# Channel copies ahead of the exponentials, and two embedding tiles moved into the routing tail

### What does this kernel compute?

```python
hp = rms_norm(x, ln_ple[i])                                   # after the experts
ple_gate = jax.nn.sigmoid(jnp.einsum('bsd,de->bse', hp, w_ple_gate[i]))
ple = jnp.einsum('bsp,pd->bsd', p[i], w_ple_proj[i])          # p: 1024 x 256, projection: 256 x 1024
x = x + ple_gate * ple
return rms_norm(x, ln_final)
...
# gated_deltanet, for each chunk of tokens
decay = jnp.exp(jnp.where(incl, gc[..., :, None] - gc[..., None, :], -jnp.inf))
kk = jnp.einsum('bhnid,bhnjd->bhnij', k, k)
lower = jnp.where(strict, beta[..., None] * kk * decay, 0.0)
```

### What was edited?

Two things change. In the front stage ScalarE's copy of a channel tile moves from behind the second exponential of a pair of chunks to ahead of the first. In the routing stage the p rows of tiles 0 and 1 are transposed and projected, and kept in `e_first`, the buffer that held `squares` (the squares now use that buffer under its new name, up to the last tile). For this the projection weights are loaded in one transfer after the last tile, not in two; TensorE waits for them and for p ahead of the last tile's routing; and the last tile's routing follows a ScalarE copy of the transposed p. GpSimd issues the gather of the second pair's rows in the routing stage too, no longer at the head of the expert stage. Behind the experts, tiles 2 to 7 are left, with their semaphore counts shifted by `EARLY = 2`.

```diff
@@ -375,10 +375,10 @@
                     act.activation(y_sb[:, s], ps[s][:], ACT.Copy).then_inc(ch_copied, 1)
 
                 for c in range(NT):
+                    if c % 2 == 0:
+                        copy_channels(NQKV + c // 2)
                     act.wait_ge(diff_done, c + 1)
                     act.activation(dec[:, c % 2], dec[:, c % 2], ACT.Exp).then_inc(exp_done, 1)
-                    if c % 2:
-                        copy_channels(NQKV + c // 2)
                 for ct in range(NQKV + NT // 2, NCT):
                     copy_channels(ct)
                 for t in range(NT):
...
@@ -1021,8 +1022,10 @@
         m_g, m_1, m_2 = S["m_g"], S["m_1"], S["m_2"]
         v, rc_ok, hot_ok, rank_done, rank_ok, slot_ok, cnt_done, tab_done = (sem(n) for n in (
             "rt_v", "rc_ok", "r_hot_ok", "rank_done", "rank_ok", "slot_ok", "cnt_done", "tab_done"))
+        ep_done, epT_ok, ee_done, ee_ok = (sem(n) for n in ("ep_done", "epT_ok", "ee_done", "ee_ok"))
         PT = PLE // P
-        p_all, w_p = S["p_all"], S["w_p"]
+        p_all, w_p, e_first = S["p_all"], S["w_p"], S["e_first"]
+        pT = z_sb[:, 0].rearrange("p (t k n) -> p t k n", t=EARLY, k=PT)
         half = lambda x, h: x[:, h * 512:(h + 1) * 512]
         far_ok = sem("far_ok")
         const_ok = sem("o_const")
@@ -1056,9 +1059,8 @@
                         sp.wait_ge(x_ok, t + 1)
                         load_rows(t + 2, t % 2)
                     if t == NT - 1:
-                        for k in range(PT):
-                            sp.wait_ge(mm_done, NT - 1 + k)
-                            sp.dma_start(w_p[:, k, :], A["w_ple_proj"][0].rearrange("(p k) c -> p k c", k=PT)[:, k, :]).then_inc(S["p_in"], 16)
+                        sp.wait_ge(mm_done, NT)
+                        sp.dma_start(w_p, A["w_ple_proj"][0].rearrange("(p k) c -> p k c", k=PT)).then_inc(S["p_in"], 16)
                         sp.wait_ge(x_ok, NT)
                         sp.dma_start(p_all, A["p"][0, 0].rearrange("(t p) c -> p t c", p=P)).then_inc(S["p_in"], 16)
                         for s in range(2):
@@ -1123,11 +1125,12 @@
                 for s in range(2):
                     pool.wait_ge(h_out[s], 16 * (NT // 2 + 1))
                 pool.wait_ge(S["tab_ok"], 1)
-                pool.tensor_copy(S["token_at"][:, 0:1], tab[:, 1, 0:1]).then_inc(S["token_ok"], 1)
-                pool.wait_ge(S["token_ok"], 1)
-                pool.indirect_dma_start(out=h_sb[:, 0, :], out_offset=None, in_=S["h_d"],
-                                        in_offset=bass.IndirectOffsetOnAxis(ap=S["token_at"][:, 0:1].bitcast(U32), axis=0),
-                                        bounds_check=SEQ - 1, oob_is_err=False).then_inc(S["xg_in"][0], 16)
+                for s in range(2):
+                    pool.tensor_copy(S["token_at"][:, s:s + 1], tab[:, 1, s:s + 1]).then_inc(S["token_ok"], 1)
+                    pool.wait_ge(S["token_ok"], s + 1)
+                    pool.indirect_dma_start(out=h_sb[:, s, :], out_offset=None, in_=S["h_d"],
+                                            in_offset=bass.IndirectOffsetOnAxis(ap=S["token_at"][:, s:s + 1].bitcast(U32), axis=0),
+                                            bounds_check=SEQ - 1, oob_is_err=False).then_inc(S["xg_in"][s], 16)
 
             @block.scalar
             def _(act):
@@ -1171,7 +1174,16 @@
                 act.wait_ge(gs_sum, 1)
                 for t in range(NT):
                     step(t, t % 2, t // 2, t == 0, t == NT - 1)
+                def copy_e(t, h):
+                    act.wait_ge(ee_done, 2 * t + h + 1)
+                    act.activation(half(e_first[:, t], h), p_x[:, h, :], ACT.Copy).then_inc(ee_ok, 1)
+
+                act.wait_ge(ep_done, 1)
+                act.activation(pT.rearrange("p t k n -> p (t k n)"), p_m[:, 0:EARLY * PT, :].rearrange("p k n -> p (k n)"), ACT.Copy).then_inc(epT_ok, 1)
                 h_copy(NT - 1)
+                for t in range(EARLY):
+                    for h in range(2):
+                        copy_e(t, h)
 
             @block.vector
             def _(dve):
@@ -1395,13 +1407,34 @@
                 turn_g(0, True)
                 for t in range(NT):
                     step(t, t % 2, t // 2, t == 0, t == NT - 1)
+                def turn_p():
+                    for t in range(EARLY):
+                        for k in range(PT):
+                            last = pe.transpose(p_m[:, PT * t + k, :], p_all[:, t, k::PT], ident[:])
+                    last.then_inc(ep_done, 1)
+
+                def embed(t, h):
+                    pe.wait_ge(epT_ok, 1)
+                    if t == 0:
+                        pe.wait_ge(x_ok, NT)
+                    else:
+                        pe.wait_ge(ee_ok, 2 * t - 1 + h)
+                    for k in range(PT):
+                        last = pe.matmul(p_x[:, h, :], pT[:, t, k, :], half(w_p[:, k, :], h), start=k == 0, stop=k == PT - 1)
+                    last.then_inc(ee_done, 1)
+
                 for t in range(NT - 3):
                     table(t)
                 h_transposes(NT - 1, 1)
-                table(NT - 3)
+                pe.wait_ge(S["p_in"], 32)
+                turn_p()
                 route(NT - 1)
                 earlier(NT - 2)
                 within(NT - 2)
+                table(NT - 3)
+                embed(0, 0)
+                embed(0, 1)
+                embed(1, 0)
                 earlier(NT - 1)
                 within(NT - 1)
                 for t in range(NT):
@@ -1409,6 +1442,8 @@
                 last.then_inc(cnt_done, 1)
                 table(NT - 2)
                 table(NT - 1)
+                embed(1, 1)
+
 
 def stage_experts_and_embedding(nc, A, S):
 
...
@@ -1569,11 +1604,6 @@
                         for s in range(2):
                             gather(((b + 1) % 2) * NP + ((b + 1) * (NP - 2) + s) % NP, s, b * NP + (NP + s))
                     pairs(pool, lambda: None, body, last)
-                pool.tensor_copy(token_at[:, 1:2], tab[:, 1, 1:2]).then_inc(token_ok, 1)
-                pool.wait_ge(token_ok, 2)
-                pool.indirect_dma_start(out=xg[:, 1, :], out_offset=None, in_=h_d,
-                                        in_offset=bass.IndirectOffsetOnAxis(ap=token_at[:, 1:2].bitcast(U32), axis=0),
-                                        bounds_check=SEQ - 1, oob_is_err=False).then_inc(xg_in[1], 16)
                 passes(pool, one_pass)
                 pool.memset(nh[:], -0.5).then_inc(nh_ok, 1)
                 pool.wait_ge(nh_ok, 1)
...
@@ -1664,18 +1694,16 @@
                 n = passes(pe, one_pass)
 
                 def turn_p(t):
-                    if t == 0:
-                        pe.wait_ge(p_in, 48)
-                    if t >= 2:
-                        pe.wait_ge(pT_ok, t - 1)
+                    if t >= EARLY + 2:
+                        pe.wait_ge(pT_ok, t - EARLY - 1)
                     for k in range(PT):
                         last = pe.transpose(p_t[t % 2][:, k, :], p_all[:, t, k::PT], ident[:])
                     last.then_inc(pt_done, 1)
 
                 def embed(t):
-                    pe.wait_ge(pT_ok, t + 1)
+                    pe.wait_ge(pT_ok, t - EARLY + 1)
                     for h in range(2):
-                        i = 2 * t + h
+                        i = 2 * (t - EARLY) + h
                         if i >= 4:
                             pe.wait_ge(e_ok, i - 3)
                         for k in range(PT):
@@ -1693,17 +1721,17 @@
                 def gate(t, h):
                     pe.wait_ge(fT_ok, t + 1)
                     if t == 0:
-                        pe.wait_ge(e_ok, 2 * NT - 3 + h)
+                        pe.wait_ge(e_ok, 2 * (NT - EARLY) - 3 + h)
                     else:
                         pe.wait_ge(gt_ok, 2 * t - 1 + h)
                     for k in range(KT):
                         last = pe.matmul(half(p_y, h), fT[:, t % 2, k, :], half(w_g[:, k, :], h), start=k == 0, stop=k == KT - 1)
                     last.then_inc(g_done, 1)
 
-                turn_p(0)
-                turn_p(1)
+                turn_p(EARLY)
+                turn_p(EARLY + 1)
                 pe.wait_ge(ys_ok, n * NP + 1)
-                for t in range(NT - 1):
+                for t in range(EARLY, NT - 1):
                     embed(t)
                     if t + 2 < NT:
                         turn_p(t + 2)
...
@@ -1764,14 +1792,13 @@
                         act.wait_ge(xn_ok, t - 1)
                     squares(t, 0, s2_ok)
 
-                copy_p(0)
-                copy_p(1)
+                copy_p(EARLY)
+                copy_p(EARLY + 1)
                 act.wait_ge(ple_in, 32)
                 for k in range(KT):
                     act.activation(w_g[:, k, :], w_g[:, k, :], ACT.Copy, scale=lnp[:, k:k + 1]).then_inc(wg_ok, 1)
-                    if k % 2 and k // 2 + 2 < NT - 1:
-                        copy_p(k // 2 + 2)
-                copy_p(NT - 2)
```

(22 more changed lines are left out.)

### What did one profiled run look like?

The page is one execution under the profiler, slowest core; times in us unless marked ns, Lnnn a source line. Parts: engine busy times, 40 slices in busy tenths (PEclk is TensorE's granted clock), DMA queues, the critical chain, the costliest instruction groups (busy, mean ns, idle before and its releaser), DMA issues. The chain is left out here.

```text
span 1595.4 us, 17302 instructions
## 1 busy us (share of the span) xinstructions
PE 1431.5 (90%) x6050; PEld 765.1 (48%) x6050; DVE 550.3 (34%) x875; ACT 362.9 (23%) x663; POOL 259.8 (16%) x382
## 2 busy tenths in 40 slices
PE   6999999999989999999999587887877878789997
PEld 4455854444457787776555333322232323334443
DVE  3323024325037766664354422111121121114443
ACT  2212122100035555553221010010000100004222
POOL 1000000100024433343110111111111111110110
PEclk8999999999999999999999799899898999999999
DMA  5212034642441112104311499999999999982230
GB/s 189 68 65 80 0 134 131 168 129 72 97 141 40 40 42 70 40 7 184 119 67 53 180 374 420 421 420 420 418 410 402 407 399 405 405 346 86 79 119 39
DMA packets 107657, 306.49 MB, mean 192 GB/s; under 512 B 22608, under 2 KB 61152, under 8 KB 81888
## 3 DMA queue, kind: packets, MB, share of 16 engines
q1 hardware_dynamic: 97824, 289.16, 47.9%
q0 software_dynamic: 9792, 16.80, 2.8%
HBM read 284.89 MB, written 39.90 MB: 204 GB/s over the span
## 5 line engine op out<-in xcount | busy, mean ns | idle before, releaser
L1611 PE MATMUL pe_gu<-w_gu,xT 128*64 128x512 f32 x1024 | 267.4, 682 | 96.7 <-DMA w_gu<-in_w_expert_up 90.9
L251 PE MATMUL ps<-wide,gst 128*128 128x512 f32 x640 | 284.9, 605 | 3.2 <-DVE wide L404 3.2
L1611 PEld LDWEIGHTS pe_gu<-w_gu,xT 128*64 128x64 f32 x1024 | 82.5, 155 | 259.7 <-issue 257.8
L251 PEld LDWEIGHTS ps<-wide,gst 128*128 128x128 f32 x640 | 123.3, 195 | 154.4 <-issue 152.7
L1816 DVE TENSOR_TENSOR hs<-sg,pe_gu 128x256 f32<-128x256 f32 x32 | 13.5, 422 | 361.3 <-ACT sg L1727 361.3
L832 DVE TENSOR_TENSOR_SCAN Pm<-rem,Pm 128x128 f32<-128x128 f32 (+3 forms) x96 | 107.9, 1124 | 76.4 <-ACT brk L766 76.2
L1329 PE MATMUL p_x<-wide,pw 128*128 128x512 f32 x256 | 115.1, 602 | 2.1 <-DVE mx L1189 1.4
L1629 PE MATMUL pe_y<-wide,hTe 128*64 128x512 f32 x512 | 115.5, 592 | 1.1 <-DVE ys L1821 1.1
L928 POOL TENSOR_TENSOR wt<-brk,Pm 128x128 f32<-128x128 f32 (+3 forms) x96 | 88.6, 923 | 164.3 <-DVE Pm L832 162.2
L265 PE MATMUL psk<-w_tok,wide 128*128 128x260 f32 (+1 forms) x384 | 111.7, 453 | 0.0
L1700 PE MATMUL pe_y<-w_gu,xT 128*128 128x512 f32 x256 | 111.2, 592 | 0.0
(11 more groups left out here) (297 smaller groups left out, 1525.0 us busy)
## 6 DMA issues: line engine op xcount, KB each, us to landing
w_gu<-in_w_expert_gate SPq DMA_DIRECT2D x64, 1024.0 KB, 12.0
w_gu<-in_w_expert_up SPq DMA_DIRECT2D x64, 1024.0 KB, 16.7
wide<-in_w_expert_down SPq DMA_DIRECT2D x64, 1024.0 KB, 19.7
gst<-in_w_in SPq DMA_DIRECT2D x20, 512.0 KB, 4.1
wide_tab<-y_d SPq DMA_DIRECT2D x8, 1024.0 KB, 5.6
qkv_d<-y_sb SPq DMA_DIRECT2D x12, 512.0 KB, 2.6
qk_st<-rows_d SPq DMA_DIRECT2D x8, 768.0 KB, 9.7
gst<-qkv_d SPq DMA_DIRECT2D x8, 768.0 KB, 5.7
```

Of the source, the lines that this page charges most:

```text
L251: last = pe.matmul(ps[s][:, c], w_ct[:, s, k, :], hT[:, k, c], start=k == 0, stop=k == KT - 1)
L1611: last = pe.matmul(p_gu[e * CAP:(e + 1) * CAP, :], xT[:, s, k, e * CAP:(e + 1) * CAP], wv[:, e, :, k, :], start=k == 0, stop=k == KT - 1)
```

### What were the times without the change?

| what | value |
|---|---|
| time, median of 3 runs | 1591.45 us (1588.23 to 1597.12) |
| profiled execution, its own time | 1597.12 us |
| profiled execution, span | 1595.4 us |
| busy: TensorE, VectorE, ScalarE, GpSimd | 1431.5, 550.3, 362.9, 259.8 us |
| mean granted TensorE clock | 0.955 of full speed |

### What was predicted before the run?

The prediction took TensorE to set the projection stretch's end, with later work shifting behind its stops. Front +19, routing tail +5 and embedding -7 summed to +17 us, so 1608 us, range 1597 to 1616.

### Faster or slower?

Slower: a run takes 1.6% more time than it did.

The changed kernel takes 1617.18 us (median of 4 runs, 1614.32 to 1620.54) against 1592.27 us before (4 runs): 1.0156 times as long, 95% interval 1.0121 to 1.0191. The forecast was slower, 1608 us in a range of 1597 to 1616, so the direction holds and the time lies above the range.

A forecast was written before the change was run, and what follows sets the result against it.

The forecast's parts named there:

- The main cause: Front stage: exponential now follows copy and projection, so TensorE stands still about 8.2 us per pair instead of 3.60.
- The front's size: Front stage's projection stretch: 4.6 + 8.2 + 4.6 and 1.8 more, about 19 us lost, shifting all later work.
- three longer stops and one slower projection: Front stage: stops grow by 4.6, 8.2 and 4.6 us; a projection following a stop takes 15.67 us, not 13.90.
- The embedding's gain: Behind the experts: two embedding tiles leave a stretch where TensorE runs without a gap, 3.60 us each, 7.2 us gained.
- The gate weights: Behind the experts: scaled well before their first use, they shouldn't become the wait; no size given.
- the routing tail: End of routing stage: last tile's logits wait for p, and the second gather and later weight load add, about 5 us lost.
- the later start of the last routing: Routing tail: last tile's logits stand behind p's load, its transposes and a ScalarE copy, 3 to 4 us.
- all the rest: Routing tail: second gather's issue and projection weights loading later, ahead of h's store, bring 3 to 4 us to about 5.
- The later store of these rows, h: Routing tail: projection weights now load later, ahead of the store of h; part of the about 5 us, not sized separately.
- The strongest way to the other side: Front's stops absorbed in later loads, early embedding fits routing's idle time: 7 us gained, about 1585 us; faster given 0.08.

### Why the prediction had the direction right and the time too low

**The main cause, as forecast.** The change is 1.6% slower because ScalarE's copy of a projected tile now stands ahead of the even chunk's exponential. The copy can't start before the projection ends, so the exponential, its products on VectorE, the second chunk's exponential and the triangles, on which TensorE's key products wait, no longer run under the projection but behind it: TensorE stood still 4.4 us ahead of a pair's first key product and 2.7 ahead of its second, where it had stood still only ahead of the second, 3.6 us, and not at all in the middle pair. The new order alone took 1616.3 us against 1596.3 (ratio 1.0134, 1.0111 to 1.0158), and the rest of the change without it took 1595.3 against 1596.3 (ratio 1.0009, 0.9988 to 1.0029). The Trainium skill, "TensorE: Matmul & The Clock Gate", section "Architectural detail: the array is 16× 32×32, not 1× 128×128", says that ScalarE's queue is strictly first in, first out; the trace agrees: an exponential whose input was ready at 287.58 us began at 290.90, as the copy ahead of it ended.

**The front's size, as forecast.** The prediction summed three longer stops and one slower projection to 19 us. From the end of projection 12 to the start of projection 16 it was 78.9 us after 60.0, +19.0. One shape was off: it had about 8.2 us of idle ahead of the second key product, and the trace has 4.4 ahead of the first and 2.7 ahead of the second, because the first product, too, needs a triangle that VectorE takes only after the even chunk's products. That the sum agrees so closely is in part luck. From one projection's end to the start of the next, the three pairs took 4.6, 9.3 and 4.2 us more, where it had 4.6, 8.2 and 4.6; and the projections between them took 0.8 us more together (14.82 for 15.67 and 15.59 for 13.90), where it had 1.8. With the copy moved only between the two exponentials, so that the second one alone follows the projection, the same stretch took 65.1 us: each exponential behind the projection costs its share.

**The embedding's gain, as forecast.** Two tiles fewer behind the experts were to give 7.2 us; the stretch went from 29.84 to 22.51 us, 7.3 less. The gate weights did not become the wait.

**The step that failed: the routing tail, put at 5 us, was 9.0.** From the last tile's addition to the experts' first transposes it took 36.1 us after 27.1. The prediction allowed 3 to 4 us for the later start of the last routing, and that was 3.6 (5.0 in the trace of the routing part alone, where TensorE waited longer for the load of p). It then had only 1.5 us for all the rest, which was 5.4. Two parts of that had no term: the routing itself took 3.69 us instead of 2.00, at a granted clock of 0.50 instead of 1.00 (1.7), and the way from its end to the read of the table grew by 1.1 with the embedding products on it. (The table itself came 2.3 us later; before, the read had waited for the store of the rows that the gather reads, which hid the other 1.2.) The third was sized too low: from the read to the experts' first transposes it took 2.6 us more. The second gather's copy, wait and issue show 2.0 of these; no run left that gather out, so the other 0.6 stay open. The later store of these rows, h, which the prediction named, stayed hidden in the changed kernel: the read waited for the table. With the wait for p, its transposes, its copy and the products moved behind the table, the routing started 7.1 us behind the addition again and took 2.00, the read waited for the store and came 2.5 us later than before, and the tail still took 4.9 us more than before.

**The total.** The prediction's 19 + 5 - 7 gave +17; with 9.0 for the tail it is +20.7, 1612 us on the 1591.45 it started from, inside the range. The measured medians lie 24.9 apart, with 19.3 to 30.4 us in the interval (1.21% and 1.91% of 1592). The remaining 4 us are within that interval, and no stretch of the traces shows them. The starting point is the likeliest place for them: 13 later runs of the kernel before have a median of 1596.34 us, and the changed kernel's 1617.18 lies 20.8 above that. How much a start can vary is seen in the two profiles themselves: the same instructions up to projection 12 took 278.2 us in one, with a clock of 0.92 in the first 62 us, and 274.3 in the other, with 1.00. The range's upper end, 1616, lay 8 us above the forecast and left too little for both the tail and this.

**The strongest way to the other side didn't come about.** It had the front's stops absorbed by slack behind. With the front's order alone changed, the last addition came 19.9 us later and the first embedding product behind the experts 19.8 us later: nothing was absorbed.

### What carries over to other kernels?

In an engine's ordered list, an instruction that waits for the pacing engine's current piece of work must not stand ahead of one that the pacing engine's next piece waits for: look in the timeline for which input is ready first, and add up the whole chain that the swap puts behind the pace. Work that is moved into the idle time of a latency chain can bring its own wait, its own issue and a slower clock with it; here the tail lost 9.0 us to gain 7.3 later, and 4.9 once the wait and the work stood behind the chain's last product. How far back the loss came from is seen from instructions that both traces have, with the stretch between them as the unit.

### What did the runs show of the hardware?

The last tile's routing, 16 small products, took 3.69 us with TensorE at a granted clock of 0.50 (906 to 911 us; 1.2 of 2.4 GHz), after 1.19 busy us in the 5.11 us before it started, while TensorE waited for p and for ScalarE's copies; with p's part moved behind the table it took 2.00 us at 1.00, after 3.77 busy us in the 5.75 before. The Trainium skill, "TensorE: Matmul & The Clock Gate", section "What's actually happening", has the clock gated by how busy the array has been, at half rate when idle; the trace agrees.

A wait that delays one short instruction can therefore cost more than itself: 3.6 us of delay brought 1.7 us of slower products. And the early embedding products, though they held up the last tile's rank (the product that counts which place in the table each token gets) by 3.3 us (11.4 against 8.1 from the routing's start, with and without them ahead of it), cost only 1.5 net, since 1.7 came back between the rank and the read. Most of that is VectorE's order: while the rank was late, VectorE finished the table input of the preceding tile, so the last tile's was ready 1.3 us behind the rank, not 2.5. The rest is TensorE: the last products of the table then ended 0.8 us behind that input, at a granted clock of 1.00 (0.69 and 0.71 us for four each), and 1.3 us behind it at 0.50 with the embedding products moved away (2.20 us for eight).
